# PEER expert stage on one Trainium2 core: the order in which SP asks for the gates, Gelu rows and value tiles of the first two key pairs

## The chip, the cores and the metric

The kernel runs on one core of a Trainium2 chip. The metric is the device time of one execution in microseconds (us), the median of several executions. Engines are TensorE (PE), VectorE (DVE), ScalarE (ACT), GpSimd (POOL) and SyncE (SP). SP computes nothing here; it waits for semaphores and issues DMAs. ScalarE and GpSimd issue DMAs too.

## What is computed

The program is a chain of two transformer blocks on 512 tokens of width 1024. The change lies in the PEER layer of the first block: 16384 experts, 128 keys x 128 keys, of which each of 8 heads picks 16 for each token. The reference gathers; the kernel computes most of it densely.

```python
def one_block(args):
    xb, ib, gb = args
    u = expert_u[ib]
    a = jax.nn.gelu(jnp.einsum('thkd,td->thk', u, xb).astype(jnp.float32), approximate=False)
    w = (gb * a).astype(expert_v.dtype)
    return jnp.einsum('thk,thkd->td', w, expert_v[ib])
```

Here `ib` are the picked experts and `gb` the softmax of their scores.

## The kernel before

352 of the 512 tokens (`DENSE_T`) go through all experts: for each first key, 128 experts, `up` is h x U, then Gelu, then the product with a gate that is zero for experts not picked, then `down`, the product with V. Keys are taken in pairs (`GT` = 2), so there are `Q` = 64 pairs. The remaining tokens are treated by gathered rows: GpSimd gathers 128 rows of 4 KB at a time into a ring of six buffers (`got_rows`, L1998), VectorE reduces them (L2091).

The stage before, `spread_gates`, makes the gates. It writes them by key to memory in blocks of 64 tokens: five whole blocks (`gates_by_key`) and a last one of 32 tokens (`last_gates_by_key`), each as four stores from ScalarE's queue. Even blocks count on `gates_stored[0]`, odd ones on `gates_stored[1]`; the last block, number 5, is odd. A block's buffer is one of two, so ScalarE fills it for block 5 only after block 3 is stored. The same stage and those ahead of it compute the up product and the Gelu of the first 32 keys (16 pairs, `EQ`) and store them as `early_gel`. The first two value tiles are loaded there too.

The stage `experts` reads them back. Its engines run side by side, each in its own program order:

- SP: per pair q `down_in` (two value tiles of 512 KB into the single buffer `v_in`, each after `v_lo` of the pair before has been made from it), `gates_in` (five pieces of 64 KB into `gate_in`, one of 32 KB into `gate_last`, all six on one semaphore `j_g0` or `j_g1`), and `gel_ready` (352 KB into `gel_in`). `gate_in`, `gate_last` and `gel_in` have two buffers, for even and odd pairs.
- ScalarE: `v_hi`, a copy of the value tile in the matmul's format (L2064), and `peer_w_hi` (L2072).
- VectorE: `v_lo` (L2104), for each key of the pair `peer_w` = Gelu x gate (L2121 for the whole blocks, L2123 for the last) and `peer_w_lo` (L2125), then two gathered rows. For `peer_w` it waits for the Gelu rows and for all six gate pieces of the pair.
- TensorE: first `up` of pairs 16 and 17 (L2011, 96 products), then `down` of pairs 0 to 15 (L2023, 36 products each), then `up` and `down` by turns. A `down` waits for `peer_w_lo` and `v_lo` of its pair.
- GpSimd: clears buffers, waits for the last gate store, then gathers.

Before its first load SP waits for the stores of all early Gelu rows (`gel_stored`); `last_gates` is the wait for all odd gate blocks.

Of the kernel before, what the change touches and what calls it, by code (L numbers as in the profile page):

```python
# [1735 lines left out]
STORED = 16 * PIECES_A_BLOCK  # L1736
# [166 lines left out]
def experts(g, gates, last_gate, early_gel, rows_at, rows_gate, acc, opening):  # L1903
# [7 lines left out]
    EQ = EARLY // GT  # L1911
    AHEAD = 2
    NB = len(BLOCKS)
# [12 lines left out]
    with ExitStack() as ctx:  # L1926
# [18 lines left out]
        with stage(nc, names + " j_zero j_uhi j_ulo j_vhi j_vlo j_a j_gelu j_wfront j_w j_whi j_wlo j_o "  # L1945
                   "j_pad j_used j_rgel j_rw " + rings) as (block, s):

            def last_gates(eng):
                eng.wait_ge(opening.gates_stored[1], STORED * (NB // 2))

            @block.sync
            def _(sp):
                def up_in(q):
                    for e in range(GT):
                        sp.wait_ge(s["j_ulo"], (q - EQ - 2) * GT + e + 1)
                        sp.dma_start(u_in[:, e, :], a["u_tiles"][q * GT + e].rearrange("p c e -> p (c e)")).then_inc(opening.u_loaded[e], 16)

                def down_in(q):
                    for e in range(GT):
                        sp.wait_ge(s["j_vlo"], (q - 1) * GT + e + 1)  # L1960
                        t = q * GT + e
                        sp.dma_start(v_in[:, e, :], a["expert_v"][0, t * P:(t + 1) * P, :]).then_inc(opening.v_loaded[e], 16)

                def gates_in(q):
                    if q >= 2:
                        sp.wait_ge(s["j_w"], (q - 1) * GT)
                    for b in range(NB - 1):
                        sp.dma_start(gate_in[:, q % 2, b], gates[b, :, q * GT:(q + 1) * GT, :]).then_inc(s[f"j_g{q % 2}"], 16)
                    sp.dma_start(gate_last[:, q % 2], last_gate[:, q * GT:(q + 1) * GT, :]).then_inc(s[f"j_g{q % 2}"], 16)
                def gel_ready(q):  # L1970
                    if q >= 2:
                        sp.wait_ge(s["j_w"], (q - 1) * GT)
                    sp.dma_start(gel_in[:, q % 2], early_gel[q * GT:(q + 1) * GT].rearrange("e p t -> p e t")).then_inc(s[f"j_e{q % 2}"], 16)

                for par in range(2):
                    sp.wait_ge(opening.gel_stored[par], 16 * ((EARLY_SPREADING + 1 - par) // 2))
                gel_ready(0)
                last_gates(sp)
                gates_in(0)
                for q in range(1, Q):  # L1980
                    down_in(q)
                    gates_in(q)
                    if q < EQ:
                        gel_ready(q)
                    if EQ <= q < Q - AHEAD:
                        up_in(q + AHEAD)
# [1714 lines left out]
```

## Time and profile before

| | us |
|---|---|
| three timed executions | 2867.0, 2869.14, 2869.8 |
| median | 2869.14 |
| the profiled execution, its own time | 2869.13 |
| its span in the trace | 2867.4 |
| TensorE busy | 2638.1 (92%) |
| VectorE busy | 2138.3 (75%) |
| ScalarE busy | 1319.1 (46%) |
| GpSimd busy | 840.0 (29%) |
| memory traffic | 679.99 MB, 237 GB/s in the mean |

Times in the trace are from the start of the span. A matmul's recorded time is longer than the distance to the next one, since they are pipelined; the distance is what it costs. Idle time of an engine is given in brackets with the event that ended it. A DMA's "landing" is the time from its issue to the last byte's receipt. "q1" carries what SP issues, "q0" GpSimd's gathers, "q10" ScalarE's.

### The profile page before, as it was taken

Reading aid. Unit: us, or ns where it says so; the run is one execution under the profiler, and the core shown is the slowest. Engines: PE = TensorE matmul, PEld = TensorE weight load, DVE = VectorE, ACT = ScalarE, POOL = GpSimd, SP = SyncE. Lnnn points to the kernel's source line nnn. Section 1 sums busy time; section 2 is a strip of 40 time slices with the busy share of each in tenths; the row PEclk is TensorE's granted clock in tenths of the full one; section 3 lists DMA queues with packets and bytes.
Section 4 is the critical chain, followed back from the end, with each engine's and each line's share of the span. In section 5 each row is a group of like instructions: output and inputs, shape, how many; then the busy total and the mean of one; then the engine's idle time right before and its main releaser. Section 6 shows DMA issues by size and latency. Waiting matters only on the chain. (4 is left out here: it accounts for less than half of the span.)

```text
span 2867.4 us, 36632 instructions
## 1 busy us (share of the span) xinstructions
PE 2638.1 (92%) x12808; PEld 2175.3 (76%) x12808; DVE 2138.3 (75%) x3840; ACT 1319.1 (46%) x2075; POOL 840.0 (29%) x679
## 2 busy tenths in 40 slices
PE   4899989999899999999999959978898799999994
PEld 3666768578777999999999948856687688888883
DVE  4656658879777988888888866365534799999994
ACT  3225542237533333333333344442433588888883
POOL 2300022355433656555545520001100311222210
PEclk8999989999999999999999979999899799999997
DMA  7730011436899999999999932222212999999993
GB/s 237 272 110 1 30 61 52 151 117 245 307 319 324 382 364 359 356 348 354 346 351 347 335 97 88 89 88 95 102 59 69 292 400 377 370 369 373 365 358 126
DMA packets 277858, 679.99 MB, mean 237 GB/s; under 512 B 57796, under 2 KB 110788, under 8 KB 274632
## 3 DMA queue, kind: packets, MB, share of 16 engines
q1 hardware_dynamic: 218584, 478.82, 46.8%
q0 software_dynamic: 55664, 176.23, 17.3%
q10 hardware_dynamic: 3456, 23.07, 1.9%
q8 instruction: 75, 1.23, 0.2%
q14 instruction: 79, 0.65, 0.1%
HBM read 648.03 MB, written 55.12 MB: 245 GB/s over the span
## 5 line engine op out<-in xcount | busy, mean ns | idle before, releaser
L3303 ACT ACTIVATE ex_w_hi<-expert_raw 128x1024 fp32r<-128x1024 f32 x384 | 375.3, 1073 | 40.7 <-DMA expert_raw<-in_w 18.3
L2023 PE MATMUL bank<-v_hi,peer_w_hi 128*128 128x512 f32 x768 | 301.7, 393 | 12.5 <-DVE peer_w_lo L2125 8.4
L1998 POOL DMA_INDIRECT got_rows<-in_u_rows,diff x160 | 243.5, 1522 | 228.2 <-DVE got_rows L2091 183.5
L3349 DVE TENSOR_TENSOR ex_w_lo<-expert_raw,ex_w_hi 128x1024 fp32r<-128x1024 f32 x256 | 296.2, 1218 | 8.2 <-ACT ex_w_hi L3303 7.0
L2023 PE MATMUL bank<-v_lo,peer_w_hi 128*128 128x512 f32 x768 | 300.6, 391 | 0.0
L2023 PE MATMUL bank<-v_hi,peer_w_lo 128*128 128x512 f32 x768 | 300.1, 391 | 0.0
L1998 POOL DMA_INDIRECT got_rows<-in_expert_v,diff x160 | 220.7, 1379 | 205.4 <-DVE peer_acc L2096 160.3
L2064 ACT ACTIVATE v_hi<-v_in 128x1024 fp32r<-128x1024 f32 x128 | 130.5, 1054 | 277.1 <-PE bank L2023 241.2
L2011 PE MATMUL bank<-h_hi,u_hi 128*128 128x352 f32 x768 | 248.9, 324 | 4.6 <-PEq L94 4.0
L2011 PE MATMUL bank<-h_hi,u_lo 128*128 128x352 f32 x768 | 249.1, 324 | 0.0
L2011 PE MATMUL bank<-h_lo,u_hi 128*128 128x352 f32 x768 | 248.2, 323 | 0.0
L2096 DVE SCALAR_TENSOR_TENSOR peer_acc<-got_rows,row_w,peer_acc 128x1024 f32<-128x1024 f32 x160 | 205.3, 1283 | 14.3 <-DVE peer_acc L2096 0.5
L3255 PE MATMUL bank<-ex_w_hi,row_t_hi 128*128 128x512 f32 x512 | 203.9, 398 | 5.0 <-DVE row_t_lo L3361 5.0
L3255 PE MATMUL bank<-ex_w_lo,row_t_hi 128*128 128x512 f32 x512 | 201.0, 393 | 0.0
L3255 PE MATMUL bank<-ex_w_hi,row_t_lo 128*128 128x512 f32 x512 | 200.3, 391 | 0.0
L3214 POOL DMA_INDIRECT moe_y_rows<-ht,first_slots x32 | 75.2, 2349 | 424.2 <-ACT ht L3322 379.5
L2072 ACT ACTIVATE peer_w_hi<-peer_w 128x352 fp32r<-128x352 f32 x128 | 63.2, 493 | 285.3 <-DVE peer_w L2123 285.3
L2091 DVE SCALAR_TENSOR_TENSOR got_rows<-got_rows,h_rows 128x1024 f32<-128x1024 f32 x160 | 186.5, 1221 | 1.0 <-DMA got_rows<-in_u_rows,diff 1.0
L217 POOL TENSOR_TENSOR w_lo<-ring,w_hi 128x512 fp32r<-128x512 f32 (+1 forms) x56 | 67.8, 1231 | 391.1 <-ACT w_hi L203 391.1
L2023 PEld LDWEIGHTS bank<-v_hi,peer_w_hi 128*128 128x128 f32 x768 | 144.9, 189 | 44.4 <-DVE peer_w_lo L2125 11.8
L1549 PE MATMUL bank<-ht,early_u 128*128 128x352 f32 x512 | 171.3, 468 | 6.9 <-DMA early_u<-in_u_tiles 5.8
L2023 PEld LDWEIGHTS bank<-v_hi,peer_w_lo 128*128 128x128 f32 x768 | 145.1, 189 | 30.6
(541 smaller groups left out, 6382.5 us busy)
## 6 DMA issues: line engine op xcount, KB each, us to landing
expert_raw<-in_w SPq DMA_DIRECT2D x384, 512.0 KB, 7.7
v_in<-in_expert_v SPq DMA_DIRECT2D x128, 512.0 KB, 6.7
u_in<-in_u_tiles SPq DMA_DIRECT2D x96, 512.0 KB, 6.5
ada_in<-in_w_ada SPq DMA_DIRECT2D x48, 512.0 KB, 5.1
ring<-in_w_in SPq DMA_DIRECT2D x11, 2048.0 KB, 8.2
gates_by_key<-spread ACTq DMA_DIRECT2D x20, 1024.0 KB, 9.3
gate_in<-gates_by_key SPq DMA_DIRECT2D x320, 64.0 KB
early_u<-in_u_tiles SPq DMA_DIRECT2D x32, 512.0 KB, 3.8
```

The lines of the kernel that those rows point to most:

```text
L217: eng.tensor_tensor(g.w_lo[:, k, 0:cols], g.ring[u % RING][:, k, 0:cols], g.w_hi[:, k, 0:cols].bitcast(F32), ALU.subtract).then_inc(s["z_d ...
L1549: last = pe.matmul(self.g.bank[self.banks[n % 2]][:, 0:DENSE_T], self.u[:, n % 2, k * P:(k + 1) * P], self.g.ht[:, k, 0:DENSE_T], start=(k ...
L1998: pool.indirect_dma_start(out=got[:, n % RINGS, :], out_offset=None, in_=table, in_offset=bass.IndirectOffsetOnAxis(ap=rows_at[:, n % ROWS ...
L2011: last = pe.matmul(g.bank[e][:, 0:DENSE_T], u[:, e, c], h[:, k, :], start=(n == 0), stop=(n == 3 * DC - 1))
L2023: last = pe.matmul(g.bank[2 + o][:, :], x[:, par, e, i * P:(i + 1) * P], v[par][:, e, c], start=(first and n == 0), stop=(final and i < FU ...
L2064: act.activation(v_hi[q % 2][:, e, :], v_in[:, e, :], ACT.Copy).then_inc(s["j_vhi"], 1)
L2091: dve.scalar_tensor_tensor(row, row, 1.0, h_rows[:, part, :], ALU.mult, ALU.mult, accum_out=dots[:, n:n + 1]).then_inc(s["j_used"], 1)
L2096: dve.scalar_tensor_tensor(acc[:, part, :], row, row_w[:, k:k + 1], acc[:, part, :], ALU.mult, ALU.add).then_inc(s["j_used"], 1)
L3214: pool.indirect_dma_start(out=y_rows, out_offset=bass.IndirectOffsetOnAxis(ap=first_slots[:, n:n + 1], axis=0), in_=y[:, n % 2, :], in_off ...
L3255: last = pe.matmul(g.bank[2 + which][:, :], x[:, n % 2, k, :], w[which][:, k // 2, at], start=(k == 0 and m == 0), stop=(k == DC - 1 and m ...
L3303: act.activation(hi[kind][:, c, :], raw_piece(raw, u * PIECES + c), ACT.Copy).then_inc(s["r_hi"], 1)
L3349: dve.tensor_tensor(lo[which][:, c, :], raw_piece(raw, u * PIECES + c), hi[which][:, c, :].bitcast(F32), ALU.subtract).then_inc(s["r_lo"], 1)
```

## The change

The function `gates_in` is split in two: `whole_gates_in` (the wait for a free buffer and the five whole pieces) and `last_gates_in` (the last piece). SP still waits for the Gelu stores first. Then it waits for gate blocks 1 and 3 alone (blocks 0, 2 and 4 were waited for at the end of the stage before) and issues, for pairs 0 and 1 in turn, the Gelu rows and the whole gate pieces, then the two value tiles of pair 1, then waits for the last gate block, and issues the last pieces of pairs 0 and 1. From pair 2 on the order is as before. GpSimd, ScalarE, VectorE and TensorE have the same instructions as before.

```diff
--- before.py
+++ after.py
@@ -1961,11 +1961,13 @@
                         t = q * GT + e
                         sp.dma_start(v_in[:, e, :], a["expert_v"][0, t * P:(t + 1) * P, :]).then_inc(opening.v_loaded[e], 16)
 
-                def gates_in(q):
+                def whole_gates_in(q):
                     if q >= 2:
                         sp.wait_ge(s["j_w"], (q - 1) * GT)
                     for b in range(NB - 1):
                         sp.dma_start(gate_in[:, q % 2, b], gates[b, :, q * GT:(q + 1) * GT, :]).then_inc(s[f"j_g{q % 2}"], 16)
+
+                def last_gates_in(q):
                     sp.dma_start(gate_last[:, q % 2], last_gate[:, q * GT:(q + 1) * GT, :]).then_inc(s[f"j_g{q % 2}"], 16)
                 def gel_ready(q):
                     if q >= 2:
@@ -1974,13 +1976,21 @@
 
                 for par in range(2):
                     sp.wait_ge(opening.gel_stored[par], 16 * ((EARLY_SPREADING + 1 - par) // 2))
-                gel_ready(0)
+
+                sp.wait_ge(opening.gates_stored[1], STORED * (NB // 2 - 1))
+                for q in range(2):
+                    gel_ready(q)
+                    whole_gates_in(q)
+                down_in(1)
                 last_gates(sp)
-                gates_in(0)
+                for q in range(2):
+                    last_gates_in(q)
                 for q in range(1, Q):
-                    down_in(q)
-                    gates_in(q)
-                    if q < EQ:
+                    if q >= 2:
+                        down_in(q)
+                        whole_gates_in(q)
+                        last_gates_in(q)
+                    if 2 <= q < EQ:
                         gel_ready(q)
                     if EQ <= q < Q - AHEAD:
                         up_in(q + AHEAD)
```

## Rows read from the trace of the kernel before

**Rows 1.** Windows: us; PE, PEld, DVE, ACT, POOL busy; clock, DMA share, GB/s.

```profile
790.00:850.00 60.00, 57.99 (x253) 46.70 (x252) 44.93 (x80) 20.84 (x26) 20.37 (x14) 1.00 0.95 326
910.00:1000.00 90.00, 89.36 (x472) 80.61 (x471) 82.39 (x135) 33.20 (x48) 54.76 (x37) 1.00 1.00 370
```

**Rows 2.** Groups, 750 to 912 us: busy, mean | idle before, releasers.

```profile
L2064 ACT ACTIVATE v_hi<-v_in 128x1024 fp32r<-128x1024 f32 x34 | 35.9, 1059 | 38.7 <-DMA v_in<-in_expert_v 29.4 <-PE bank L2023 8.5 <-PEq L94 0.8
```

**Rows 3.** Waits of TensorE, 786 to 912 us: total, times, longest.

```profile
PE bank L2023 <- DVE peer_w_lo L2125: 6.8, 6, 2.1
```

**Rows 4.** Waits of SP's queue, 740 to 790 us.

```profile
SPq L1973 <- DMA early_gel<-early_gel: 8.3, 1, 8.3
SPq L1968 <- DMA last_gates_by_key<-spread: 1.1, 1, 1.1
```

**Rows 5.** DMA issues of SP in order of time: start, us, what.

```profile
759.05 0.38 SPq L1973 DMA_DIRECT2D gel_in<-early_gel  x1
760.57 2.23 SPq L1968 DMA_DIRECT2D gate_in<-gates_by_key  x5
762.85 0.44 SPq L1969 DMA_DIRECT2D gate_last<-last_gates_by_key  x1
763.34 0.91 SPq L1962 DMA_DIRECT2D v_in<-in_expert_v  x2
764.28 3.49 SPq L1968 DMA_DIRECT2D gate_in<-gates_by_key  x5
...
768.30 0.60 SPq L1973 DMA_DIRECT2D gel_in<-early_gel  x1
```

**Rows 6.** Order of time of ScalarE's queue and of GpSimd: last gate store, first gather.

```profile
747.31 2.04 ACTq L1869 DMA_DIRECT2D last_gates_by_key<-spread  x4
...
760.83 1.09 POOL L1998 DMA_INDIRECT got_rows<-in_u_rows,diff  x1 [7.47 <-DMA last_gates_by_key<-spread]
```

**Rows 7.** Order of time of VectorE, pairs 0 and 1.

```profile
769.25 0.49 DVE L2121 TENSOR_TENSOR peer_w<-gel_in,gate_in 128x320 f32<-128x320 f32 x1 [5.55 <-DMA gate_last<-last_gates_by_key]
...
772.11 0.53 DVE L2125 TENSOR_TENSOR peer_w_lo<-peer_w,peer_w_hi 128x352 fp32r<-128x352 f32 x1 [0.62 <-ACT peer_w_hi L2072]
...
774.85 2.35 DVE L2104 TENSOR_TENSOR v_lo<-v_in,v_hi 128x1024 fp32r<-128x1024 f32 x2
778.80 0.49 DVE L2121 TENSOR_TENSOR peer_w<-gel_in,gate_in 128x320 f32<-128x320 f32 x1 [1.60 <-DMA gel_in<-early_gel]
...
781.67 0.53 DVE L2125 TENSOR_TENSOR peer_w_lo<-peer_w,peer_w_hi 128x352 fp32r<-128x352 f32 x1 [0.62 <-ACT peer_w_hi L2072]
```

**Rows 8.** Order of time of TensorE: stage start, first down products.

```profile
750.75 0.63 PE L2011 MATMUL bank<-h_hi,u_hi 128*128 128x352 f32 x1 [3.98 <-PEq L94]
...
755.83 0.33 PE L2011 MATMUL bank<-h_hi,u_lo 128*128 128x352 f32 x1
755.99 0.33 PE L2011 MATMUL bank<-h_hi,u_hi 128*128 128x352 f32 x1
...
772.74 0.68 PE L2023 MATMUL bank<-v_hi,peer_w_hi 128*128 128x512 f32 x1 [4.02 <-issue]
...
776.20 0.42 PE L2023 MATMUL bank<-v_hi,peer_w_lo 128*128 128x512 f32 x1
...
782.61 0.39 PE L2023 MATMUL bank<-v_hi,peer_w_hi 128*128 128x512 f32 x1
```

**Rows 9.** DMA traffic of 759 to 763.5 us; issues with us to landing.

```profile
DMA packets 746, 0.70 MB, mean 155 GB/s; under 512 B 74, under 2 KB 712, under 8 KB 746
...
gel_in<-early_gel SPq DMA_DIRECT2D x1, 352.0 KB, 3.1
```

**Rows 10.** DMA traffic of 763.5 to 777.4 us, with the shares of the queues.

```profile
DMA packets 2693, 5.05 MB, mean 363 GB/s; under 512 B 543, under 2 KB 1669, under 8 KB 2692
...
q0 software_dynamic: 863, 3.14, 60.9%
...
gel_in<-early_gel SPq DMA_DIRECT2D x1, 352.0 KB, 10.5
```

## Prediction before the run

> **What bounds the kernel at this place.** I read the stretches by engine first, then the waits of each engine, then the order of time between 735 and 790 us, then the DMA traffic of the same stretch. The PEER expert stage begins at 750.75 us [rows 8]. From 910 us on TensorE is without a gap (89.36 busy of 90.00 us), and from 790 to 850 us nearly so (57.99 of 60.00 us) [rows 1]. Of the first 16 key pairs, what TensorE loses after its first product is 6.8 us in 6 waits for `peer_w_lo` [rows 3]; behind those stands the single `v_in` buffer: ScalarE's `v_hi` copy waited 29.4 us for it in this stretch [rows 2]. Each `v_in` is asked for only when `v_lo` of the pair before is made, so the pairs form a self-timed chain. The consequence is what the reader is to take along: what moves the first pair in time moves all that follows. There is no later place with slack to swallow a shift, and a pair can't be caught up by more than TensorE's own pace.
>
> The first pair starts so. SP waits 8.3 us for the receipt of the last early Gelu row, and then only 1.1 us for the last gate store [rows 4]. `gel_in` goes out at 759.05, the five whole gate pieces from 760.57, the last piece at 762.85, then two value tiles (763.34), the second pair's gates (764.28) and Gelu rows (768.30) [rows 5]. VectorE sits idle 5.55 us until the last piece has landed, and begins `peer_w` at 769.25; the pair's second `peer_w_lo`, at 772.11 for 0.53 us, ends at 772.64 [rows 7], and the first down product starts at 772.74, after 4.02 us without work [rows 8]. Hence the first start is the landing of the slowest DMA of pair 0 plus 3.49 us.
>
> **The change, part by part.**
>
> *The early wait.* Everything in the new block still stands behind the wait for the Gelu store. So nothing can be asked for before 759.05. The whole gate pieces gain the 1.1 us of [rows 4] and no more, as the receipt of the last gate store comes only 1.5 us after SP is free. The new wait on `gates_stored[1]` for blocks 1 and 3 costs nothing: ScalarE had to pass the same count before it filled the buffer whose store it issues at 747.31 [rows 6].
>
> *What is now ahead of the last piece of pair 0.* Before: one `gel_in` and five whole pieces. After: in addition the second `gel_in`, five more whole pieces and two value tiles; the last piece itself is asked for after them. By SP's issue times [rows 5]: 759.05, 0.43 for `gel_in`, 2.28 for five pieces (760.57 to 762.85), 0.5 for the second `gel_in`, 2.3 to 3.5 for five pieces (both cases are in the rows), 0.94 for two value tiles. That makes 765.5 to 766.7 instead of 762.85; I take 766.1, 3.3 us later. All of it is on the path that sets the first product, since VectorE waits for all six pieces of pair 0 together.
>
> *How long it then takes to land.* In the trace the last piece needed 6.4 us (762.85 to 769.25). The transfers of SP stand in line behind each other: `gel_in` of pair 0, with nothing ahead of it, landed in 3.1 us [rows 9], the one of pair 1, asked for behind two value tiles and six gate pieces, in 10.5 us [rows 10]. Now the last piece has the two value tiles (1.05 MB) right ahead of it. From 763.5 to 777.4 us the 16 engines are full (5.05 MB at 363 GB/s), and 60.9% of them is the row gathers of POOL [rows 10], which start at 760.83 as before [rows 6] and put six gathers of 0.52 MB (3.15 MB) beside the line. Sum of what moves before the last piece: `gel_in` twice 0.72 MB, whole pieces ten times 0.66 MB, values 1.05 MB, gathers 3.15 MB: 5.58 MB. Of this 0.70 MB moved up to 763.5 [rows 9], and the earlier requests fill some of the idle DMA time there, I estimate 0.3 MB more. 4.6 MB at 363 GB/s are 12.6 us: 776.1, with the piece itself 776.3. That is 7.0 us later than 769.25. The low bound is the 6.4 us latency unchanged, 772.5 or 3.3 us later; below it stands 3.1 us as for the unhindered `gel_in`, 769.2, which is no delay. The high bound is 5.58 MB less only the 0.70 MB, 13.4 us, and some 1 us for the slowest engine: 778 or 8.7 us later. I take 7.0, since the gathers had moved 3.14 MB, all but a remainder, by 777.4 though SP's transfers ran beside them: they aren't held back by SP's line but hold it back.
>
> The Trainium skill (DMA: Bandwidth & Descriptors, Queues, rings and completion order) says that SP has one ring on each of the 16 engines and that descriptors are consumed in ring order, while the engine goes round the queues that have work. The 3.1 against 10.5 us agree with it; by that rule it is the 7.0, without it the 3.3 us.
>
> *TensorE's clock.* It has 4.0 us without work today and about 11 us after. Its first 8 products of the down phase take 3.46 us (772.74 to 776.20), 0.43 each against 0.227 later (36 products to 782.61) [rows 8]: 1.6 us lost. The other restart in the rows, 750.75 to 755.83, has 17 steps in 5.08 us, where the next one takes 0.16: 2.3 us lost. So 0 to 0.7 us more; I take 0.3.
>
> *What comes back.* Pair 1: its gates and Gelu rows are there long before; VectorE's 1.60 us wait at 778.80 [rows 7] goes. But down product 1 starts at 782.61 only because product 0 ended, 0.4 us after `peer_w_lo` was ready (782.20). So this gain is covered by TensorE. What is left of it: `v_lo` of pair 2 can start some 0.4 us sooner relative to the products, and with fewer leftovers in SP's line the next value tiles may land sooner, up to 0.7 us. I take 0.5 us back, bounds 0 and 1.1. The v tiles of pair 1 asked for a little later cost nothing: `v_lo` of pair 1 is started by VectorE's own order at 774.85, and that moves along with the first start. Pairs from 2 on: the same instructions in the same order.
>
> Sum: +7.0 + 0.3 - 0.5 = +6.8 us. The profiled execution took 2869.13 us with a span of 2867.4, as good as the median of the runs, 2869.14. Forecast: 2875.9 us.
>
> **The rivals.**
>
> *Only the issue is later (25%).* The last piece needs its 6.4 us whatever stands ahead. For it speaks that in today's trace its latency already has 352 KB and the gathers in it; against it the 10.5 us of the second `gel_in`. +3.3 + 0.3 - 0.5 = +3.1: 2872.2 us. It decides if the last piece lands before about 773.5.
>
> *Not slower (8%).* The small last piece slips through beside the value tiles, as an engine that is done with its share of them goes on at once. It has to land within 3.1 us of its request, 769.2; then the start is where it was, and the 0.5 us come back, to 2868.6 us. It takes that speed in a line that carries 363 GB/s, which only the lone `gel_in` had, so it is unlikely. For a real gain by more than 0.2% nearly all 6.8 us of the six later waits [rows 3] would have to vanish by the lighter line: 3%.
>
> *The whole line is slower than its bytes (7%).* Small gate packets (512 bytes and fewer) beside the gathers: the second `gel_in` stands behind 640 of them. If the line gets only the 39% that the gathers leave and less for small packets, the last piece lands at 779 or later, +10: 2879 us.
>
> The forecast itself has 57%.
>
> **How the numbers follow.** About 0.2% (5.7 us) is what a measurement of this kernel can tell from no change. In the forecast's case the added time is 5 to 9 us (2874.2 to 2878.2); four fifths of it are over 5.7: 46%. With 7% of the slow case and 2% from the top of the first rival that is 55% slower, 42% within, 3% faster. For the range, 2870.8 to 2878.8 leaves out the not-slower cases and most of the slow one, under 2 in 10.
>
> **What would show it.** In the profile after: gate pieces from 759.5 on with no gap, then Gelu rows, five more pieces and two value tiles, the last piece of pair 0 at about 766; VectorE's first `peer_w` at 776 (772.5 by the first rival, 769 by the second), its idle time ahead of it about 12 us instead of 5.55, ended by the same DMA; first down product at 779.8; no wait of 1.6 us for pair 1's Gelu rows; the stage's later instructions all shifted by 6 to 7 us, TensorE at full clock from about 784. Wrong would make it: a landing under 774 us; a shift at 786 that isn't there any more at 910, when the chain of pairs had slack that I don't see; or a row of idle TensorE that disappears between 786 and 911.

## The result, and the profile after the change

The changed kernel takes 2874.14 us in the median of 15 executions, the kernel before 2869.14 us in 15. The ratio is 1.0023, with a 95% interval of 1.0013 to 1.0032: slower by 6.6 us (3.7 to 9.2). The profiled execution took 2875.8 us with a span of 2874.1, against 2869.13 and 2867.4.

Absolute times of two traces can't be laid on each other. In the traces of this study the stage's first up product starts anywhere between 750.75 and 757.40 us, by what happened in stages that no kernel here touches. All times below that are called "after the start" are therefore counted from that product: 750.75 us in the kernel before [rows 8], 752.91 in the changed one.

The order of time of SP's DMA issues in the changed kernel (start, us, what), which answers to [rows 5]:

```profile
761.71 0.38 SPq L1975 DMA_DIRECT2D gel_in<-early_gel  x1
762.14 2.36 SPq L1968 DMA_DIRECT2D gate_in<-gates_by_key  x5
764.54 0.43 SPq L1975 DMA_DIRECT2D gel_in<-early_gel  x1
765.02 2.50 SPq L1968 DMA_DIRECT2D gate_in<-gates_by_key  x5
767.55 0.93 SPq L1962 DMA_DIRECT2D v_in<-in_expert_v  x2
768.53 1.20 SPq L1971 DMA_DIRECT2D gate_last<-last_gates_by_key  x2
787.39 1.47 SPq L1962 DMA_DIRECT2D v_in<-in_expert_v  x2
```

The requests are as forecast. The whole pieces follow `gel_in` after 0.43 us instead of 1.52, then come the second pair's Gelu rows and whole pieces, two value tiles, and at 768.53 the two last pieces. From the first `gel_in` to the last piece of pair 0 it is 6.8 us instead of 3.8.

VectorE in the same stretch, which answers to [rows 7]:

```profile
780.54 0.49 DVE L2131 TENSOR_TENSOR peer_w<-gel_in,gate_in 128x320 f32<-128x320 f32 x1 [14.20 <-DMA gate_last<-last_gates_by_key]
...
786.14 2.36 DVE L2114 TENSOR_TENSOR v_lo<-v_in,v_hi 128x1024 fp32r<-128x1024 f32 x2
788.41 0.49 DVE L2131 TENSOR_TENSOR peer_w<-gel_in,gate_in 128x320 f32<-128x320 f32 x1
```

The one row to read is the first: 14.20 us idle ahead of the first `peer_w`, ended by the last gate piece, where it was 5.55. Counted from the first `gel_in` request the piece lands at 18.8 us (780.54 - 761.71) instead of 10.2 (769.25 - 759.05). The wait for pair 1's Gelu rows (1.60 us) is gone, as `peer_w` follows `v_lo` at 788.41 without a bracket.

TensorE, which answers to [rows 8]:

```profile
752.91 0.63 PE L2021 MATMUL bank<-h_hi,u_hi 128*128 128x352 f32 x1 [3.86 <-PEq L94]
...
784.03 0.77 PE L2033 MATMUL bank<-v_hi,peer_w_hi 128*128 128x512 f32 x1 [12.72 <-issue]
784.60 0.63 PE L2033 MATMUL bank<-v_lo,peer_w_hi 128*128 128x512 f32 x1
...
789.72 0.43 PE L2033 MATMUL bank<-v_lo,peer_w_hi 128*128 128x512 f32 x1
```

TensorE is 12.72 us without work instead of 4.02, and the first down product comes 31.12 us after the start instead of 21.99. The granted clock, which is TensorE's clock as a share of its full 2.4 GHz, shows the second effect. Windows of the kernel before, then of the changed one (us; PE, PEld, DVE, ACT, POOL busy; clock; DMA share; GB/s):

```profile
769.00:772.00 3.00, 0.00 (x0) 0.00 (x0) 1.62 (x5) 0.91 (x3) 0.00 (x0) 1.00 1.01 392
773.00:774.00 1.00, 1.00 (x3) 0.80 (x3) 1.00 (x3) 0.48 (x2) 0.00 (x0) 0.50 1.05 411
```

```profile
783.00:784.00 1.00, 0.00 (x0) 0.00 (x0) 0.59 (x2) 1.00 (x2) 0.00 (x0) 0.50 0.00 0
784.00:787.00 3.00, 2.97 (x7) 2.42 (x8) 3.00 (x5) 1.27 (x2) 1.65 (x1) 0.50 0.00 0
789.00:790.00 1.00, 1.00 (x5) 0.76 (x4) 0.38 (x2) 0.50 (x1) 0.31 (x1) 0.60 1.00 393
790.00:791.00 1.00, 1.00 (x6) 0.82 (x5) 0.66 (x3) 0.25 (x1) 0.00 (x0) 1.00 1.03 422
```

In the kernel before, the clock is still at its high level (2.4 GHz) through the short idle time and falls to the low one (1.2 GHz, 0.50) only when products run again. In the changed kernel it is low before the first product and stays so into 789: 12 steps of 0.43 us follow the first, 784.60 to 789.72, instead of 8 in all. The first down product group takes 11.0 us (31.12 to 42.11) instead of 9.9.

The DMA traffic while VectorE waits, from 766.1 to 780.5 us in 40 slices, with the shares of the queues, and then the stretch ahead of it, 761.7 to 766.1; they answer to [rows 10] and [rows 9]:

```profile
GB/s 186 270 315 384 364 371 379 376 410 393 381 347 428 403 424 394 377 404 393 418 377 404 412 424 424 378 412 423 398 398 410 426 428 366 252 119 25 23 11 0
DMA packets 2434, 4.87 MB, mean 338 GB/s; under 512 B 516, under 2 KB 1433, under 8 KB 2433
...
q0 software_dynamic: 840, 3.05, 54.7%
q1 hardware_dynamic: 1593, 1.81, 35.5%
```

```profile
DMA packets 1002, 0.81 MB, mean 185 GB/s; under 512 B 94, under 2 KB 969, under 8 KB 1002
```

The engines are full nearly to the end of the first window, the gathers have 54.7% of it, and in the last four of 40 slices (1.4 us) there is hardly anything: then `peer_w` can start. In the windows above it is 0.00 from 783 to 787: all was asked for, and the next request waits for VectorE.

From there on, 792 to 925 us, TensorE waits 4.8 us, where it was 6.8 [rows 3] (total, times, longest):

```profile
PE bank L2033 <- DVE peer_w_lo L2135: 4.8, 6, 1.1
```

### The profile page after: what moved, and what is told of

The parts are those of the page before. It is cut to its first block and busy times, and to the rows that moved or that the text cites. A ratio compares the mean times of both kernels' runs of the same rounds, so it can differ in the third digit from the quotient of the medians.

```text
span 2874.1 us, 36632 instructions
## 1 busy us (share of the span) xinstructions
PE 2637.1 (92%) x12808; PEld 2172.1 (76%) x12808; DVE 2140.7 (74%) x3840; ACT 1319.3 (46%) x2075; POOL 842.0 (29%) x679
```

## The experiments

A small table first, since most kernels differ only in the order of requests. Times are us after the start: A the first down product, B the end of `v_lo` of pair 1, C the second down product group, D the first up product after pair 15, and then D - B. The ratio is to the kernel before on the same chip.

| kernel | A | B | C | D | D - B | ratio (95%) |
|---|---|---|---|---|---|---|
| before | 21.99 | 26.45 | 31.86 | 165.53 | 139.1 | 1 |
| before, again | 21.53 | 26.00 | 31.40 | 159.68 | 133.7 | single |
| changed | 31.12 | 35.59 | 42.11 | 172.24 | 136.7 | 1.0023 (1.0013 to 1.0032) |
| changed, again | 30.50 | 34.96 | 41.39 | 171.10 | 136.1 | single |
| 1 last piece first | 19.69 | 29.81 | 33.16 | 165.85 | 136.0 | 0.9996 (0.9983 to 1.0009) |
| 2 values behind | 26.60 | 31.06 | 36.67 | 165.94 | 134.9 | 1.0000 (0.9989 to 1.0011) |
| 3 values ahead | 25.00 | 29.46 | 34.79 | 165.39 | 135.9 | 0.9994 (0.9980 to 1.0007) |
| 4 gathers held | 23.38 | 32.23 | 35.59 | 170.10 | 137.9 | 1.0017 (1.0005 to 1.0030) |
| 5 pair 0 ahead of both waits | 17.73 | 22.96 | 29.84 | 161.17 | 138.2 | 0.9986 (0.9976 to 0.9996) |
| 6 held start | 31.33 | 35.79 | 41.91 | 169.52 | 133.7 | 1.0026 (1.0014 to 1.0038) |
| 7 values early too | 18.57 | 23.02 | 26.81 | 157.61 | 134.6 | 0.9977 (0.9967 to 0.9986) |
| 8 two gathers first | 18.07 | 23.15 | 26.52 | 162.50 | 139.4 | 0.9998 (0.9987 to 1.0009) |
| 9 all early | 22.50 | 26.96 | 32.36 | 162.94 | 136.0 | 1.0003 (0.9994 to 1.0012) |
| 10 first part alone | 19.54 | 24.00 | 31.51 | 164.22 | 140.2 | 1.0012 (1.0000 to 1.0023) |

**The same kernels again.** No edit.

> The kernel before, once more, for a second trace: how far the same kernel's 16 first pairs vary. From the first up product to the first down product: 21.99 us in the first trace, to the first up product after pair 15: 165.5. Theory (the pairs' chain starts at the end of pair 1's v_lo, 26.4 us, and takes 135 to 139 from there): 21 to 23, 26 to 27, and 162 to 166. Rival (the chain is set by something that varies by many us from execution to execution): the last figure is off by over 4.

> The changed kernel, once more, for a second trace: first down product at 31.12 us after the first up product in the first trace, v_lo of pair 1 ends at 35.6, up product after pair 15 at 172.2. Theory (a fixed line of bytes ahead of the last piece): 30 to 32, 35 to 36.5, 170 to 173. Rival (accident of one execution): first down product under 28 or over 34.

The kernel before took 2867.47 us, the changed one 2874.59. The opening (A to C) repeats within 0.7 us in both. The changed kernel's first request and its first `peer_w`:

```profile
761.56 0.38 SPq L1975 DMA_DIRECT2D gel_in<-early_gel  x1
...
780.34 0.49 DVE L2131 TENSOR_TENSOR peer_w<-gel_in,gate_in 128x320 f32<-128x320 f32 x1 [13.95 <-DMA gate_last<-last_gates_by_key]
```

18.78 us again, after 18.83. So the late landing is a property of the order. What doesn't repeat is the rest of the 16 pairs: 139.1 and 133.7 us for the same kernel. The rival of the first expectation came true in that one figure (D is 5.9 us off). The traces show where the difference lies: from pair 1 on TensorE's waits are 6.8 us in the first trace of the kernel before and 2.7 in the second, and in the first the clock falls once more, behind the longest of these waits (the product, then a window behind it):

```profile
853.35 0.50 PE L2023 MATMUL bank<-v_hi,peer_w_hi 128*128 128x512 f32 x1 [2.08 <-DVE peer_w_lo L2125]
```

```profile
855.00:856.00 1.00, 1.00 (x4) 0.82 (x3) 1.00 (x3) 0.93 (x1) 1.00 (x1) 0.50 0.20 69
```

Of a difference in D in single traces only what is larger than that counts.

**6: the start held, the requests untouched.** The kernel before, and in VectorE's program a wait for pair 1's Gelu rows (`j_e1`) ahead of the first `peer_w`:

```diff
                         dve.wait_ge(s[f"j_g{q % 2}"], (q // 2 + 1) * 16 * NB)
+                        if q == 0:
+                            dve.wait_ge(s["j_e1"], 16)
```

> The kernel before with all requests in their old order; VectorE alone is held ahead of the first peer_w until the Gelu rows of pair 1 have landed (28.0 us after the first up product). Theory (only the late start of pair 0 and with it of v_lo of pair 1 costs): first down product at 31 to 32, v_lo of pair 1 ends at 36, up product after pair 15 at 170 to 173, 2873 to 2877 us, as in the changed kernel. Rival (the loss comes from the order of requests itself, not from the late start): up product after pair 15 below 168 and within 2 us of the kernel before.

It took 2876.54 us against 2869.64. VectorE:

```profile
782.79 0.49 DVE L2123 TENSOR_TENSOR peer_w<-gel_in,gate_in 128x320 f32<-128x320 f32 x1 [14.69 <-DMA gel_in<-early_gel]
```

The same late start without the changed order gives the same loss within the noise, 1.0026 against 1.0023. D was half a microsecond under the expected 170. This shows that the late `peer_w` of pair 0 is enough to explain the change's loss.

**2 and 3: what ahead of the last piece costs.** In both the last piece of pair 0 is taken out of its place, in 2 ahead of the value tiles, in 3 ahead of the second pair's Gelu rows and whole pieces, while the value tiles stay ahead of it:

```diff
 # 2
-                down_in(1)
                 last_gates(sp)
                 for q in range(2):
                     last_gates_in(q)
+                down_in(1)
```

```diff
 # 3
-                for q in range(2):
-                    gel_ready(q)
-                    whole_gates_in(q)
+                gel_ready(0)
+                whole_gates_in(0)
                 down_in(1)
                 last_gates(sp)
-                for q in range(2):
-                    last_gates_in(q)
+                last_gates_in(0)
+                gel_ready(1)
+                whole_gates_in(1)
+                last_gates_in(1)
```

> As the changed kernel, but the two value tiles of pair 1 (1.05 MB) are asked for behind the last pieces. Theory A (as in the prediction, all bytes of line and gathers have to be moved first): 1.05 MB less at 363 GB/s is 2.9 us, first down product at 28.2 us after the first up product. Theory B (line and gathers take turns packet by packet, so what stands ahead costs its own turns and the gathers need not be finished): the 256 value packets had some 48 a microsecond, 5 to 6 us less, first down product at 25 to 26. Rival (only the issue is later): 1 us less, 30.

> Only the value tiles of pair 1 stand ahead of the last piece of pair 0; Gelu rows and whole gate pieces of pair 1 are behind it. Theory A (all bytes first): 0.69 MB less than in the changed kernel, 1.9 us, first down product at 29. Theory B (turns by packet): 896 packets less ahead, they had 100 to 140 a microsecond beside the gathers, 6 to 7 us less, first down product at 24 to 25. Rival (only the issue is later): 3 us less, 28.

They took 2869.91 and 2869.29 us against 2870.28. VectorE in 2 (first request at 759.88), then in 3 (first request at 761.36):

```profile
774.40 0.49 DVE L2131 TENSOR_TENSOR peer_w<-gel_in,gate_in 128x320 f32<-128x320 f32 x1 [11.02 <-DMA gate_last<-last_gates_by_key]
```

```profile
774.24 0.49 DVE L2132 TENSOR_TENSOR peer_w<-gel_in,gate_in 128x320 f32<-128x320 f32 x1 [9.35 <-DMA gate_last<-last_gates_by_key]
```

From the first request to the landing it is 14.5 and 12.9 us, against 18.8 in the changed kernel and 10.2 before. A is 26.6 and 25.0: nearer to what turns by packet give (25 to 26 and 24 to 25) than to what bytes alone would give (28.2 and 29), though 2 lies 0.6 us above its range. The rival, that only the request's own time counts (30 and 28), is excluded by both. In 3 the 896 packets of Gelu rows and gate pieces are behind the last piece and only 0.69 MB less ahead of it, yet it lands 6 us sooner.

The packets themselves can be counted where both queues have work (packets, MB, share of the engines). First kernel 3, from 770.74 to 776.74 us, where SP's queue carries Gelu rows and gate pieces, then the changed kernel from 773.91 to 777.91, where it carries the value tiles:

```profile
q0 software_dynamic: 531, 1.93, 80.7%
q1 hardware_dynamic: 531, 0.49, 23.8%
```

```profile
q0 software_dynamic: 234, 0.87, 54.4%
q1 hardware_dynamic: 232, 0.76, 48.2%
```

One packet of SP's queue moves for one packet of the gathers, whatever their sizes. A small packet thus costs SP's line a turn, as a large one does, only a somewhat shorter one: 531 turns in 6 us carried 0.49 MB, 232 turns in 4 us carried 0.76 MB. The Trainium skill (DMA: Bandwidth & Descriptors, Queues, rings and completion order) has the engines go round their queues by packet and take each ring in order. The counts agree with the first; the landings of 2 and 3, earlier by what was taken from ahead of the piece, agree with the second.

**4: the gathers taken from beside the line.** The changed kernel, and in GpSimd's program

```diff
                 last_gates(pool)
+                pool.wait_ge(s["j_w"], 1)
                 for n in range(2 * ROWS):
```

> The changed kernel with GpSimd's gathers held until the first peer_w is made. Theory (the gathers beside the line are what makes it long): SP's 2.46 MB alone take 8 to 9 us from the first request, first down product at 20 to 21 us after the first up product instead of 31; but the first two gathered rows then come 5 us after the first peer_w and hold VectorE ahead of v_lo of pair 1, which ends at 29 to 31. Up product after pair 15 at 165 to 168, 2867 to 2870 us. Rival (SP's line is slow by itself, by its small packets): first down product stays above 26.

It took 2874.51 us against 2869.64. VectorE (first request at 762.55):

```profile
773.95 0.49 DVE L2132 TENSOR_TENSOR peer_w<-gel_in,gate_in 128x320 f32<-128x320 f32 x1 [6.83 <-DMA gate_last<-last_gates_by_key]
...
779.92 1.23 DVE L2102 SCALAR_TENSOR_TENSOR got_rows<-got_rows,h_rows 128x1024 f32<-128x1024 f32 x1 [2.58 <-DMA got_rows<-in_u_rows,diff]
...
782.79 1.23 DVE L2102 SCALAR_TENSOR_TENSOR got_rows<-got_rows,h_rows 128x1024 f32<-128x1024 f32 x1 [1.63 <-DMA got_rows<-in_u_rows,diff]
...
783.94 2.36 DVE L2115 TENSOR_TENSOR v_lo<-v_in,v_hi 128x1024 fp32r<-128x1024 f32 x2
```

The last piece lands 11.4 us after the first request instead of 18.8: of the line's length 7.4 us are the gathers beside it. I had expected 8 to 9 us, A at 20 to 21 (it is 23.4) and 2867 to 2870 us; the line by itself is slower than its bytes. And the gain is lost at once, since the gathered rows are now late (2.58 and 1.63 us) and stand ahead of `v_lo` in VectorE's order. B is 32.2, 3 us below the changed kernel, and the time still 4.9 us (1.4 to 8.6) above the kernel before.

**1 and 10: the first part of the change alone.** The last piece directly behind pair 0's whole pieces; in 1 followed by Gelu rows, whole pieces and value tiles of pair 1, in 10 by the old order (value tiles, whole pieces, last piece, Gelu rows).

```diff
 # 1
-                for q in range(2):
-                    gel_ready(q)
-                    whole_gates_in(q)
-                down_in(1)
+                gel_ready(0)
+                whole_gates_in(0)
                 last_gates(sp)
-                for q in range(2):
-                    last_gates_in(q)
+                last_gates_in(0)
+                gel_ready(1)
+                whole_gates_in(1)
+                down_in(1)
+                last_gates_in(1)
```

```diff
 # 10
-                for q in range(2):
-                    gel_ready(q)
-                    whole_gates_in(q)
-                down_in(1)
+                gel_ready(0)
+                whole_gates_in(0)
                 last_gates(sp)
-                for q in range(2):
-                    last_gates_in(q)
+                last_gates_in(0)
+                down_in(1)
+                whole_gates_in(1)
+                last_gates_in(1)
+                gel_ready(1)
```

> The last piece of pair 0 is asked for right behind pair 0's whole pieces, everything of pair 1 behind it. Measured against the first up product, the first down product came at 21.99 us before the change and at 31.12 after it. Theory (the last piece stands in SP's line behind pair 1's transfers, and these behind the gathers): with 3.4 us less issue time and nothing of pair 1 ahead it lands no later than before the change; first down product at 20 to 22, time 2867 to 2869 us, that is 6 to 7 us less than the changed kernel. Rival (the stage simply starts later, or the earlier whole pieces of pair 1 load the engines whatever the order): first down product stays above 27.

> Only the first part of the change: the whole gate pieces of pair 0 are asked for ahead of the last gate store's receipt, everything after that in the old order (last piece, value tiles of pair 1, its gates, its Gelu rows). Theory (the early request gains at most SP's wait of 1.1 us, the loss of the change is all in what was put ahead of the last piece): first down product at 20.5 to 21.5 us after the first up product (21.99 and 21.53 in the two traces of the kernel before), v_lo of pair 1 ends at 25 to 26, ratio 0.999 to 1.0, no difference that can be measured. Rival (the new place of the requests costs by itself): first down product later than 23.

1 took 2869.2 us against 2870.28, 10 took 2869.06 against 2866.19 (on different occasions). VectorE in 1:

```profile
767.74 0.49 DVE L2132 TENSOR_TENSOR peer_w<-gel_in,gate_in 128x320 f32<-128x320 f32 x1 [4.13 <-DMA gate_last<-last_gates_by_key]
...
778.41 1.23 DVE L2115 TENSOR_TENSOR v_lo<-v_in,v_hi 128x1024 fp32r<-128x1024 f32 x1 [4.99 <-ACT v_hi L2075]
```

VectorE in 10:

```profile
768.34 0.49 DVE L2132 TENSOR_TENSOR peer_w<-gel_in,gate_in 128x320 f32<-128x320 f32 x1 [2.98 <-DMA gate_last<-last_gates_by_key]
...
780.35 0.49 DVE L2132 TENSOR_TENSOR peer_w<-gel_in,gate_in 128x320 f32<-128x320 f32 x1 [4.06 <-DMA gel_in<-early_gel]
```

Both start 2 us sooner than the kernel before, and neither is measurably faster: 1 lies between 4.9 us faster and 2.6 slower, 10 between 0 and 6.6 us slower, against an expected ratio of 0.999 to 1.0. Intervals of this width could hide a gain of 2 us in 1; the traces show how it is lost. In 1 the value tiles, now last in line, hold the first `v_lo` of pair 1 by 4.99 us. In 10 the Gelu rows of pair 1 hold `peer_w` by 4.06 us, and C is 31.5, as before. So the first down product's time alone isn't what counts; three transfers of the opening have to be there: the last piece of pair 0, the value tiles of pair 1, the Gelu rows of pair 1. What one gets earlier the next one gives back. That 10 is slower than the kernel before is not shown, and its trace gives no reason for it.

**5, 7, 8 and 9: the requests ahead of the Gelu wait as well.** The wait that stands ahead of everything in the changed kernel is for Gelu rows of later pairs; it can go behind the opening. 5 asks so for pair 0 alone, 7 for pair 0 and the value tiles of pair 1, 9 for all of the changed kernel's order. 8 is 5 with the third gather held until pair 0's `peer_w` are made.

```diff
 # 7
-                for par in range(2):
-                    sp.wait_ge(opening.gel_stored[par], 16 * ((EARLY_SPREADING + 1 - par) // 2))
-
                 sp.wait_ge(opening.gates_stored[1], STORED * (NB // 2 - 1))
-                for q in range(2):
-                    gel_ready(q)
-                    whole_gates_in(q)
+                gel_ready(0)
+                whole_gates_in(0)
                 down_in(1)
                 last_gates(sp)
-                for q in range(2):
-                    last_gates_in(q)
+                last_gates_in(0)
+                for par in range(2):
+                    sp.wait_ge(opening.gel_stored[par], 16 * ((EARLY_SPREADING + 1 - par) // 2))
+                gel_ready(1)
+                whole_gates_in(1)
+                last_gates_in(1)
```

```diff
 # 5, against 7
-                down_in(1)
                 last_gates(sp)
                 last_gates_in(0)
                 for par in range(2):
                     sp.wait_ge(opening.gel_stored[par], 16 * ((EARLY_SPREADING + 1 - par) // 2))
-                gel_ready(1)
+                down_in(1)
                 whole_gates_in(1)
                 last_gates_in(1)
+                gel_ready(1)
```

```diff
 # 8, against 5
+                    if n == 2:
+                        pool.wait_ge(s["j_w"], GT)
                     if n >= RINGS:
```

```diff
 # 9, against the changed kernel
-                for par in range(2):
-                    sp.wait_ge(opening.gel_stored[par], 16 * ((EARLY_SPREADING + 1 - par) // 2))
 ...
                 for q in range(2):
                     last_gates_in(q)
+                for par in range(2):
+                    sp.wait_ge(opening.gel_stored[par], 16 * ((EARLY_SPREADING + 1 - par) // 2))
```

> Gelu rows and whole gate pieces of pair 0 are asked for at the start of the stage, ahead of both waits (the Gelu wait is put behind the last piece of pair 0; the rows of the first pairs were stored stages ago). Last piece of pair 0 right after its wait, all of pair 1 behind it. Theory: the last gate store is delayed by at most 1.7 us (0.69 MB), the last piece lands by 14 us after the first up product, the first down product follows the last up product at about 18 with no wait and at full clock; gain against the kernel before 4 us of waiting plus 1.6 us of slow clock, 2863 to 2865 us. Rival (the chain of value tiles bounds the first 16 pairs, so that an earlier start is given back): first down product at 18, but pairs 2 to 15 are not earlier, 2867 to 2869 us.

> As the experiment that asks for pair 0's Gelu rows and whole pieces ahead of both waits, and the value tiles of pair 1 ahead of them too. In that experiment the last gate store's receipt came at 10.5 us after the first up product, first down product 17.73, v_lo of pair 1 ended at 23.0, second down product 29.8 after a wait of 3.8 for pair 1's Gelu rows. Theory (all queues share the engines' bytes): the receipt comes up to 3 us later, first down product at 18 to 20, v_lo of pair 1 ends at 23 to 24.5, second down product at 27 to 28; 2864 to 2867 us. Rival (the value tiles don't delay the gate store, since the queues take turns by packet): receipt at 10.5 still, v_lo of pair 1 at 22.

> As the experiment that asks for pair 0's Gelu rows and whole pieces ahead of both waits, but GpSimd makes only the two gathers that pair 0's turn needs and holds the next until pair 0's peer_w are made. Theory (the gathers lengthen SP's line): pair 1's Gelu rows land 3 to 5 us sooner, second down product at 26 to 27 us after the first up product instead of 29.8, v_lo of pair 1 still at 22 to 23, 2863 to 2866 us. Rival (the held gathers come too late for pair 1's turn and push v_lo of pair 2 by what was won): down products from the third on no earlier.

> The order of the changed kernel with nothing but the place of the Gelu wait changed: it is put behind the whole block, so that Gelu rows and whole pieces of both pairs and the value tiles are asked for from the start of the stage, ahead of the last gate store's receipt. Theory (the loss of the change is that the last piece has 2.4 MB and the gathers ahead of it in line; here the 2.4 MB move while the store is under way): the store's receipt comes 3 to 6 us later, at 13 to 16 us after the first up product, the last piece lands 2 to 3 us behind it, first down product at 19 to 22, v_lo of pair 1 ends at 24 to 27, 2865 to 2870 us, 5 us and more below the changed kernel. Rival (the order itself is bad wherever it starts): first down product over 26.

5 took 2866.24 us against 2870.28. 7, 8 and 9 took 2862.93, 2867.36 and 2868.88 against 2867.33. In 7, SP and VectorE, and a window over its first down products:

```profile
753.00 0.38 SPq L1975 DMA_DIRECT2D gel_in<-early_gel  x1
753.42 2.77 SPq L1968 DMA_DIRECT2D gate_in<-gates_by_key  x5
756.65 1.81 SPq L1962 DMA_DIRECT2D v_in<-in_expert_v  x2
763.78 0.33 SPq L1971 DMA_DIRECT2D gate_last<-last_gates_by_key  x1
764.21 0.38 SPq L1975 DMA_DIRECT2D gel_in<-early_gel  x1
...
768.11 0.49 DVE L2131 TENSOR_TENSOR peer_w<-gel_in,gate_in 128x320 f32<-128x320 f32 x1 [1.87 <-DMA gate_last<-last_gates_by_key]
...
775.99 0.48 DVE L2131 TENSOR_TENSOR peer_w<-gel_in,gate_in 128x320 f32<-128x320 f32 x1
```

```profile
770.00:775.00 5.00, 4.60 (x23) 3.78 (x22) 4.37 (x9) 2.40 (x3) 3.79 (x4) 1.00 1.01 371
```

7 has all three in time: the first down product starts 0.7 us behind the last up product, the second at 26.8 instead of 31.9, and VectorE is idle for 1.87 us where the changed kernel has 14.20. Of the 5 us at C, 3.4 are the earlier start and 1.6 the clock, which stays at its high level here. The gain is 6.6 us (4.0 to 9.5), and more than the 2864 to 2867 us expected. 5 lacks the Gelu rows of pair 1 in time (C is 29.8), and gains all the same: 4.0 us (1.1 to 6.9), less than the 2863 to 2865 us expected. Whether 7 is better than 5 is not shown, as their intervals overlap.

8 gets C to 26.5, as expected, 3.3 us ahead of 5, but takes the time of the kernel before. VectorE and TensorE at pair 2:

```profile
791.21 0.49 DVE L2133 TENSOR_TENSOR peer_w<-gel_in,gate_in 128x320 f32<-128x320 f32 x1 [2.11 <-DMA gel_in<-early_gel]
...
794.65 0.50 PE L2035 MATMUL bank<-v_hi,peer_w_hi 128*128 128x512 f32 x1 [4.31 <-DVE peer_w_lo L2137]
```

The third group of down products starts at 39.3 us, after 4.31 us of waiting, and the clock then falls to 0.50 for 3.4 us. In the kernel before this group starts at 40.0, in 7 at 36.8. So most of what 8 won is gone at pair 2, which is its rival's result: three transfers in time are not enough when those of the next pair come late. In 9 (first up product at 755.78), GpSimd's first gather and VectorE:

```profile
766.79 1.09 POOL L2007 DMA_INDIRECT got_rows<-in_u_rows,diff  x1 [8.39 <-DMA last_gates_by_key<-spread]
...
774.78 0.49 DVE L2130 TENSOR_TENSOR peer_w<-gel_in,gate_in 128x320 f32<-128x320 f32 x1 [5.73 <-DMA gate_last<-last_gates_by_key]
```

The last store's receipt comes 11.0 us after the start, where it was 10.1 before and 10.6 in the changed kernel. I had expected 13 to 16. The store's packets are hardly held up by what SP adds; from 760.8 to 763.8 us ScalarE's queue (q10) and SP's take turns too, and the store's packets are the larger ones:

```profile
q10 hardware_dynamic: 252, 0.91, 73.8%
q1 hardware_dynamic: 250, 0.33, 30.1%
```

So more than half of SP's 2.4 MB is still ahead of the last piece, which lands 8 us behind the receipt. The last 3 us of that are a tail: from 771.8 to 774.8 us SP's queue moves 15 packets, the gathers 333. The first down product comes 8.6 us sooner here than in the changed kernel for no other reason than the early requests, and the kernel is still no faster than the kernel before.

## Why the prediction was right, and where it was not

*The early wait, and the order of requests.* Right. 1.1 us gained, no cost for the new wait, the last piece of pair 0 asked for 3.0 us later (forecast 3.3). In experiment 10 this gain by itself shortens nothing that can be measured.

*The landing of the last piece.* Right in its cause, too small in size: +7.0 forecast, with 8.7 as the high bound, +8.6 measured from the first request (18.8 - 10.2), +9.3 in the second pair of traces (18.78 - 9.44), which is outside the bound. Two terms of the sum were off. The earlier requests filled only 0.1 MB more of the idle DMA time (0.81 MB against 0.70), not 0.3; and the last 1.4 us before the landing carry hardly any bytes, a tail that a sum of bytes has not. The bytes model itself was the wrong tool, though near the truth in this order: experiments 2 and 3 follow turns by packet. The reason given for it, that the gathers aren't held back by SP's line, holds only beside small packets (80.7% of the engines for the gathers); beside the value tiles they got 54.4%.

*The clock.* +0.3 forecast, bounds 0 and 0.7, +1.1 measured. I took the cost of a restart from two short idle times. The longer one let the clock fall ahead of the first product, so that the whole slow time lay on the products.

*What comes back.* -0.5 forecast. Between A and D the first two traces give -2.4 us and the second two +2.4, in the mean none, with the 1.1 us of the clock in it. So about 1 us may come back; the spread of 5.4 us of the same kernel hides it. The term is not shown.

*The rule behind the sum: what moves the first pair moves all.* This step failed as I put it. In experiments 1, 2 and 3 the first down product lies between 19.7 and 26.6 us, and D between 165.4 and 165.9. None of the three took measurably longer than the kernel before. In 1 the first down product moved and pair 1 didn't follow it. Nearer is that the chain starts with pair 1, at `v_lo` and the second `peer_w`: over the 14 traces D - B is 133.7 to 140.2 us while B goes from 23.0 to 35.8. That is argued and not shown: the same kernel alone spans 5.4 us of it, and in experiment 2 B was 4.6 us later as well and the time the same (3.2 us less to 3.2 more). In the changed kernel B and C moved with A (+9.1 and +10.3), which is why the sum came out.

*The total.* +6.8 forecast, 6.6 measured (3.7 to 9.2) by the ratio, 5.0 by the medians. D differs by 6.7 us in the first two traces and by 11.4 in the second two. In the first two the terms are +9.1 for A (0.5 of it because the first request itself came later), +1.1 for the clock and -3.5 for what came back: that they add up to the forecast sum is luck of that pair, where what came back made up for a landing and a clock that were taken too small; and the size of the loss is known no better than by the ratio's interval.

*The rivals.* Only the issue is later: excluded by the landing, 8.6 us instead of 3.3. Not slower: excluded. The whole line slower than its bytes: partly so, as experiments 2 to 4 show, but not to +10.

Open is why experiments 1 to 3 are 3 to 4 us faster than a straight line through B would have them, that is, whether a shift of 3 to 5 us is swallowed where one of 9 us is not. The intervals of their ratios are 6 to 8 us wide, and their edges lie about where the line does, so no run here decides it.

## What to carry to other kernels

Asking early is not asking first: a request that is put ahead of a small one on the same queue costs the small one its place, and what another queue moves at the same time counts in turns by packet, not only in bytes. Before moving a request, list all that the first steps need and find which lands last after the move; here three transfers took that place by turns, and the largest gain was measured where all three were in time. A gain was measured only there and in 5, where the requests of pair 0 alone were early; 8, with all three in time, lost it at the next pair. The wait to look at is the first one in the engine's order: 8.3 us of SP stood behind Gelu rows that the opening didn't need, against 1.1 us that the change went for.

## What was not expected of the hardware

- Two queues that both had work moved the same number of packets: 531 and 531 (1.93 and 0.49 MB), 234 and 232, 252 and 250. What a queue gets of the bytes thus goes by how large its packets are.
- With 1.7 to 2.4 MB of loads asked for beside it, the 2 MB gate store's receipt came at 11.0 us after the start, where it came at 10.1 in the kernel before and 10.6 in the changed one.
- The same kernel's 16 first pairs took 139.1 and 133.7 us in two executions, and the stages ahead of it varied by up to 6.7 us, while the opening repeated within 0.7 us. In one of the two the clock fell again behind a wait of only 2.08 us.
